# Down products with the tokens stationary and an accumulating scatter, in a layer of attention, pooling and 32 experts

**Trace summary.** How to read it: one execution, slowest core, us unless ns; L and a number is a source line. 1 busy time by engine, 2 the same in 40 slices (tenths; PEclk the granted TensorE clock), 3 DMA queues, 4 the chain that set the end, 5 groups by cost and what they waited for, 6 DMA issues and landing times. The chain is left out here.

```text
span 2525.5 us, 48860 instructions
## 1 busy us (share of the span) xinstructions
PE 2337.2 (93%) x16342; PEld 2181.6 (86%) x16342; DVE 1820.3 (72%) x2554; ACT 1490.4 (59%) x2229; POOL 556.2 (22%) x559
## 2 busy tenths in 40 slices
PE   7979999798699999999999999999999999999950
PEld 5767777687599999999999999999999999999950
DVE  4236766734687787888788788877777887777838
ACT  4133443411467777776777777676777776777622
POOL 0020211000222222232222223222222322222326
PEclk9978667698799999999999999999999999999975
DMA  3010000222687777788777777877777787777727
GB/s 129 9 35 17 17 0 0 73 105 78 217 258 243 250 251 245 254 261 257 234 253 252 247 253 255 262 238 251 250 251 245 253 263 245 243 252 256 256 74 278
DMA packets 439240, 493.13 MB, mean 195 GB/s; under 512 B 12385, under 2 KB 418401, under 8 KB 439169
## 3 DMA queue, kind: packets, MB, share of 16 engines
q1 hardware_dynamic: 422304, 433.90, 53.9%
q0 software_dynamic: 16896, 58.73, 6.2%
HBM read 463.23 MB, written 29.36 MB: 195 GB/s over the span
## 5 line engine op out<-in xcount | busy, mean ns | idle before, releaser
L1255 DVE TENSOR_TENSOR w_lo<-raw,w_hi 128x2048 fp32r<-128x2048 f32 x384 | 878.9, 2289 | 309.6 <-ACT w_hi L1170 278.5
L1402 PE MATMUL mm<-x_s,w_hi 128*128 128x320 f32 x4096 | 1068.5, 348 | 1.1 <-issue 1.1
L1404 PE MATMUL mm<-x_s,w_lo 128*128 128x160 f32 x4096 | 966.8, 236 | 0.0
L1404 PEld LDWEIGHTS mm<-x_s,w_lo 128*128 128x128 f32 x4096 | 784.5, 192 | 0.0
L1402 PEld LDWEIGHTS mm<-x_s,w_hi 128*128 128x128 f32 x4096 | 769.9, 188 | 2.6 <-issue 1.2
L1170 ACT ACTIVATE w_hi<-raw 128x2048 fp32r<-128x2048 f32 x384 | 732.1, 1907 | 7.5 <-PEq L860 7.1
L1402 PE MATMUL mm<-a_s,w_hi 128*128 128x320 f32 x2048 | 546.8, 351 | 0.0
L1404 PE MATMUL mm<-a_s,w_lo 128*128 128x160 f32 x2048 | 487.0, 238 | 0.0
L1404 PEld LDWEIGHTS mm<-a_s,w_lo 128*128 128x128 f32 x2048 | 397.3, 194 | 0.0
L1402 PEld LDWEIGHTS mm<-a_s,w_hi 128*128 128x128 f32 x2048 | 390.1, 191 | 0.9
L1127 POOL TENSOR_TENSOR sig<-gate,sig 128x320 f32<-128x320 f32 x128 | 244.0, 1906 | 433.3 <-ACT sig L1228 433.3
(11 more groups left out here) (211 smaller groups left out, 2879.7 us busy)
## 6 DMA issues: line engine op xcount, KB each, us to landing
raw<-in_w_gate_up SPq DMA_DIRECT2D x256, 1024.0 KB, 5.4
raw<-in_w_down SPq DMA_DIRECT2D x128, 1024.0 KB, 4.8
y_rows<-y_st POOLq DMA_DIRECT2D x32, 512.0 KB, 4.7
X<-in_x SPq DMA_DIRECT2D x8, 512.0 KB, 7.3
w_qk<-in_w_in SPq DMA_DIRECT2D x8, 512.0 KB, 4.7
w_raw<-in_w_out SPq DMA_DIRECT2D x8, 512.0 KB, 5.2
x<-in_x SPq DMA_DIRECT2D x8, 512.0 KB, 8.1
h_rows<-H SPq DMA_DIRECT2D x8, 512.0 KB, 2.6
```

The source lines that it names most:

```text
L1255: nc.vector.tensor_tensor(w_lo[c_ % SPLIT][:], raw[c_ % RAW][:], w_hi[c_ % SPLIT][:].bitcast(F32), ALU.subtract).then_inc(lo_done, 1)
L1402: nc.tensor.matmul(mm[t % BANKS][:, :, 0:width], hi_[:, ko, m * P:(m + 1) * P], in_s[:, ko, :, 0:width], start=ko == 0, stop=False)
L1404: ins = nc.tensor.matmul(mm[t % BANKS][:, 0, 0:width], lo_[:, ko, m * P:(m + 1) * P], in_s[:, ko, 0, 0:width], start=False, stop=ko == KO - 1)
```

**Starting point.**

| what | value |
|---|---|
| time, median of 3 runs | 2523.23 us (2523.14 to 2525.45) |
| the profiled execution's own time, its span | 2527.22 us, 2525.5 us |
| granted TensorE clock, mean of the span | 0.925 |
| busy share of the span: PE, DVE, ACT, POOL | 93%, 72%, 59%, 22% |
| 2400 to 2410 us, in the loop: PE, DVE, ACT busy | 10.00, 9.39, 6.17 us at clock 1.00 |
| 1500 to 1600 us: PE, DVE, ACT busy; DMA share | 100.00, 79.88, 72.51 us; 0.79 |
| L1200 ACT half<-mm, 160 columns | 387 ns each |
| L1301 DVE y_col<-mm,half, 160 columns | 319 ns each, x256 |
| L1519 DVE x<-Y,gates,x in 2460 to 2466 us | four in 5.24 us |
| 2460 to 2525 us: PE, DVE, POOL busy; rate of DMA | 0.00, 58.93, 40.94 us; 285 GB/s |

**Computes.**

```python
def moe_ffn(h, w_router, b_router, w_gate_up, b_gate_up, w_down, b_down):
    logits = hf @ w_router + b_router
    top_vals, top_idx = lax.top_k(logits, 4)          # 4 of 32 experts
    gates = jax.nn.softmax(top_vals, axis=-1)
    ...
    def expert_block(args):
        xb, e = args
        gu = xb @ w_gate_up[e] + b_gate_up[e]          # 1024 -> 2 x 1024
        gate = jnp.minimum(gu[:, :1024], 7.0)
        up = jnp.clip(gu[:, 1024:], -7.0, 7.0)
        act = gate * jax.nn.sigmoid(1.702 * gate) * (up + 1.0)
        return act @ w_down[e] + b_down[e]             # 1024 -> 1024
    y = lax.map(expert_block, (x_disp, block_expert)).reshape(n_pad, D)
    out = jax.ops.segment_sum(y * row_gate[:, None], row_token, num_segments=T)

# in the layer
x = x + moe_ffn(rms_norm(x, g_moe), ...)
out = rms_norm(x, g_final)
```

**Modification.** The down products change sides: the activations of the tokens are stationary and the weights move, 512 columns at a time, so the result has tokens on partitions. Each block does this for two sets, the 128 tokens of the first segment and the 32 of the second, always both. The list of a block carries the gates too, and ScalarE multiplies the result by them as it leaves PSUM. An indirect DMA with addition puts the rows into a buffer in memory that already holds the residual `x2` plus the gated down biases, which 16 products ahead of the loop form. Slots without a token go to spare rows behind the 1024. Down weights are loaded as blocks of 512 by 512. After the last block the buffer is read back and normalised.

```diff
 # GpSimd
+                def scatter(buf, s):
+                    nc.gpsimd.indirect_dma_start(
+                        out=acc_rows, out_offset=bass.IndirectOffsetOnAxis(ap=idx_cur[0:SEG[s], s:s + 1], axis=0),
+                        in_=buf[:], in_offset=None, compute_op=ALU.add).then_inc(y_out, 16)
 ...
+                for t in range(TT):
+                    until(x2_ok, 2 * t + 2)
+                    pool.dma_start(acc_rows[t * P:(t + 1) * P, :], x2[:, t, :]).then_inc(acc_in, 16)
 ...
+                    until(y_ok, 2 * b + 2)
+                    for s, buf in enumerate((y_main, y_ext)):
+                        scatter(buf, s)
                     if not last:
-                        head(b + 1)
+                        product(b + 1, 0)
                     until(y_out, 32 * b + 32)
                     pool.sem_inc(y_free, 1)
+                    if not last:
+                        take_list()
 # ScalarE
-                def y_rows_out(b, q):
 ...
+                def y_take(b, n):
+                    act.wait_ge(mm_done, TILES * b + MM_AHEAD + MC * (GU + 2 + n) + MC)
 ...
+                    nc.scalar.activation(y_ext[:, cols], mm[0:EXT, MC + n, :], ACT.Copy,
+                                         scale=gate_cur[0:EXT, 1:2]).then_inc(ext_read, 1)
+                    nc.scalar.activation(y_main[:, cols], dn[n][:], ACT.Copy, scale=gate_cur[:, 0:1]).then_inc(y_ok, 1)
 ...
+                        if c_ == CHUNKS - 1:
+                            y_take(b, 0)
+                        if c_ == CHUNKS:
+                            if not last:
+                                halves(b + 1, 0)
+                            y_take(b, 1)
 # TensorE
+                def chunk(b, c_, width):
 ...
+                    if c_ == 1:
+                        pe.wait_ge(ext_read, 2 * b + EXT_AHEAD)
 ...
+                def down(b, c_, part, ext):
+
+                    kh, n = divmod(c_ - GU, 2)
+                    hi_, lo_ = wide(w_hi[c_ % SPLIT]), wide(w_lo[c_ % SPLIT])
+                    pe.wait_ge(a_lo_ok, PC * b + part[-1] // MC + 1)
 ...
+                    for ko in part:
+                        high, low = a_s[:, ko, 0, 0:P], a_s[:, ko, 1, 0:P]
+                        nc.tensor.matmul(dn[n][:], high, hi_[:, ko % 4, :], start=ko == 0, stop=False)
+                        nc.tensor.matmul(dn[n][:], low, hi_[:, ko % 4, :], start=False, stop=False)
+                        ins = nc.tensor.matmul(dn[n][:], high, lo_[:, ko % 4, :], start=False, stop=ko == KO - 1)
+                    if part[-1] == 4 * kh + 3:
+                        if ext:
+                            dst = mm[0:EXT, MC + n, :]
 ...
+                            for ko in range(4 * kh, 4 * kh + 4):
+                                high, low = a_s[:, ko, 0, P:SLOTS], a_s[:, ko, 1, P:SLOTS]
+                                nc.tensor.matmul(dst, high, hi_[:, ko % 4, :], start=ko == 0, stop=False)
+                                nc.tensor.matmul(dst, low, hi_[:, ko % 4, :], start=False, stop=False)
+                                ins = nc.tensor.matmul(dst, high, lo_[:, ko % 4, :], start=False, stop=ko == KO - 1)
+                        ins.then_inc(mm_done, MC)
 ...
+                for t in range(TT):
+                    for n in range(2):
 ...
+                        nc.tensor.matmul(dn[n][:], gT[:, t * P:(t + 1) * P], k["bias_dn"][:, n * HALF:(n + 1) * HALF],
+                                         start=True, stop=True).then_inc(bias_full, 1)
 ...
+                    early, late = range(4, 6), range(6, 8)
+                    down(b, GU, range(4), ext)
+                    if not last:
+                        x_transposes(b + 1, (0, 1))
+                    down(b, GU + 1, range(4), ext)
+                    if not last:
+                        x_transposes(b + 1, (2,))
+                    for part in (early, late):
+                        for c_ in (GU + 2, GU + 3):
+                            down(b, c_, part, ext)
 # combine
+                for t in range(TT):
+                    sp.dma_start(X[:, t, :], acc_rows[t * P:(t + 1) * P, :]).then_inc(acc_back[t], 16)
```

More of the change, by code:

```diff
@@ L698, in _ @@
                     sp.dma_start(h_rows[t * P:(t + 1) * P, :], H[t % 2][:]).then_inc(h_out[t % 2], 16)
+                for a in range(T, ROWS, P):
+                    n = min(P, ROWS - a)
+                    sp.dma_start(h_rows[a:a + n, :], H[(TT - 1) % 2][0:n, :]).then_inc(spare_out, 16)
                 for stored in h_out:
                     sp.wait_ge(stored, 16 * TT // 2)
+                sp.wait_ge(spare_out, 16 * -(-SLOTS // P))
             @block.scalar
@@ L836, in route @@
         top_f = sb("top_f", [P, TT, K_])
-        ex, den, rden = sb("ex", [P, TT, K_]), sb("den", [P, TT]), sb("rden", [P, TT])
+        ex, den, rden = sb("ex", [P, TT, E_]), sb("den", [P, TT]), sb("rden", [P, TT])
+        rest = [sb(f"rest{i}", [P, TT, E_]) for i in range(2)]
         iota_e = sb("iota_e", [P, E_])
@@ L853, in route @@
         rp = ps("rp", [P, TT + 1, E_])
-        bp = [ps(f"bp{i}", [P, HALF]) for i in range(2)]
+        bp = ps("bp", [P, HALF])
         tp = ps("table", [P, 3, TABLE])
@@ L907, in _ @@
                 pe.wait_ge(b_in, 32)
-                for m in range(3 * D // P):
-                    ins = nc.tensor.transpose(bp[m // 16][:, (m % 16) * E_:(m % 16 + 1) * E_],
+                for m in range(2 * D // P):
+                    ins = nc.tensor.transpose(bp[:, m * E_:(m + 1) * E_],
                                               bias_rows[:, m * P:(m + 1) * P], k["ident"][0:E_, 0:E_])
@@ L975, in _ @@
                 nc.vector.tensor_scalar(diag[:, 2, :], k["ident"][:, 0:TABLE], row_c[:], None, ALU.mult).then_inc(diag_ok, 1)
-                done(nc.vector.tensor_tensor(where[:], rank[:], base[:, None, :].to_broadcast([P, TT, E_]), ALU.add))
-                for t in range(TT):
-                    mark(nc.vector.tensor_tensor(picked[:, t], hot[:, t], where[:, t, None, :].to_broadcast([P, K_, E_]), ALU.mult))
+                dve.wait_ge(ex_ok, 1)
+                done(nc.vector.tensor_tensor(ex[:], ex[:], mask[:], ALU.mult))
+                done(nc.vector.tensor_reduce(den[:], ex[:], AX.X, ALU.add))
+                done(nc.vector.reciprocal(rden[:], den[:]))
+                done(nc.vector.tensor_tensor(k["gates"][:], ex[:], rden[:, :, None].to_broadcast([P, TT, E_]), ALU.mult))
+                left = k["gates"]
+                for i in range(3):
+                    done(nc.vector.tensor_copy(k["gate_parts"][:, :, :, i], left[:]))
+                    if i < 2:
+                        done(nc.vector.tensor_tensor(rest[i][:], left[:], k["gate_parts"][:, :, :, i], ALU.subtract))
+                        left = rest[i]
                 dve.wait_ge(table_full, 1)
@@ L1021, in experts @@
         a_s = sb("a_s", [P, KO, 2, SLOTS], F32R)
-        half = [sb(f"half{i}", [P, SLOTS]) for i in range(BANKS)]
+        half = [sb(f"half{i}", [P, MC, SLOTS]) for i in range(2)]
         gate = [sb(f"gate{i}", [P, MC, SLOTS]) for i in range(2)]
@@ L1026, in experts @@
         glu = [sb(f"glu{i}", [P, MC, SLOTS]) for i in range(2)]
[L1027 to L1031, removed]
+        y_main, y_ext = sb("y_main", [P, D]), sb("y_ext", [EXT, D])
+        neg_slot = sb("neg_slot", [P, SLOTS], BF16)
+        slot_id = sb("slot_id", [P, 2])
         hot = sb("hot_slot", [P, TT, SLOTS], BF16)
[L1033 to L1038, removed]
+        token, idx_next, idx_cur = sb("token", [P, 2]), sb("idx_next", [P, 2], I32), sb("idx_cur", [P, 2], I32)
+        gate_next, gate_cur = sb("gate_next", [P, 2]), sb("gate_cur", [P, 2])
+        b_gu = sb("b_gu", [P, 2 * D // P])
+        mm = ps("mm", [P, BANKS, HALF])
+        dn = [ps(f"dn{i}", [P, HALF]) for i in range(2)]
+        xt = [ps(f"xt{i}", [P, HALF]) for i in range(2)]
+        LIST = 480
+        lists = xt[1][:, LIST:LIST + 16].rearrange("p (s n) -> p s n", s=2)
+        x2, gT = k["x2"], y_main[0:E_, :]
         hi_done, lo_done, mm_done = sem("hi_done"), sem("lo_done"), sem("mm_done")
@@ L1140, in body @@
                             gather(b + 2)
-                            until(hot_ok, b + 2)
-                            ranks(expert_of(b + 2), b + 2)
+                            columns(expert_of(b + 2), b + 2)
                     if not last:
-                        until(sum_ok, SUM_AHEAD + TILES * b + 2 * PC * MC)
+                        until(half_ok, GU_TILES * b + GU_TILES)
                         bias_gu(expert_of(b + 1))
[L1146 to L1150, removed]
+                    until(y_ok, 2 * b + 2)
+                    for s, buf in enumerate((y_main, y_ext)):
+                        scatter(buf, s)
                     if not last:
-                        head(b + 1)
+                        product(b + 1, 0)
                     until(y_out, 32 * b + 32)
                     pool.sem_inc(y_free, 1)
-                head(0)
+                    if not last:
```

(174 more changed lines are left out.)

302 lines of the change are left out of this document (113 added, 189 removed).

**After the run.** Change in run time: +3.5%.

The change makes the kernel slower: 2611.95 us (2610.84 to 2614.02, 4 runs) against 2523.24 us (2523.14 to 2525.45, 4 runs), a ratio of 1.035 with a 95% interval of 1.0332 to 1.0368. The profiled execution has a span of 2610.5 us against 2525.5 us, 85.0 us more.

| stretch | before | after | difference |
|---|---|---|---|
| start to the first expert product | 662.9 us | 681.5 us | +18.6 |
| first to last expert product | 1768.7 us (662.9 to 2431.6) | 1888.5 us (681.5 to 2570.0) | +119.8 |
| last expert product to the end | 93.9 us | 40.5 us | -53.4 |

A forecast was written before the change was run, and what follows sets the result against it. The prediction took TensorE to bound the expert loop and counted its instructions. From 2523 us it added 125 + 35 + 12 and took off 38, giving 2657 us; it predicted 2655 us, range 2615 to 2695.

The forecast's parts named there:

- down products and transposes of y, 32 blocks: Expert loop on TensorE: new down matmuls replace pairs and transposes of y, net +3.9 us a block, +125 us over 32.
- new wait of TensorE, 31 seams: Between blocks, chunk 1 waits for the 32 tokens' banks, which ScalarE reads late: some 1.2 us for 31 times, +35 us.
- start: Ahead of the first chunk: 16 float32 bias products with adds to x2 and a store of x2, about +12 us.
- end: After the loop: 32 gathers and gated sums go (75 us), loads, normalisation and stores take about 32, scatter lands later; -38 us.
- the count of what the change does to TensorE in a block: Expert loop: TensorE sets the pace, so its down products and transposes of y were counted before and after, +3.9 us a block.
- 96 matmuls at 0.227 us, 21.8 us: Down products of a block after the change: 48 for 128 tokens, 48 for 32, each with 512 moving columns.
- The 17.8 us for what they replace: A block's down products before: 64 pairs, 16.4 us, and four groups of transposes of y, 1.4 us in all.
- The way to a faster kernel that the forecast thought strongest: 32-token products run at half time or less, new wait stays hidden: about 2495 us; chance of faster 0.04.

**Why the prediction was right in its direction and too high in its size.**

The forecast was 2655 us in a range of 2615 to 2695, and slower with a chance of 0.95. The time is 2611.95 us, slower, but below the range.

The main cause of the slowdown, foreseen as such: with tokens stationary, a down product costs what its 512 moving weight columns cost, whether 128 or 32 tokens stand. The second set, for 32 tokens, is 48 of 96 matmuls of a block, each 0.23 us, as much as those of the first. With half of the second set's matmuls left out (768 in all), and nothing else changed, the kernel took 2428.07 us (one run) instead of 2611.95, and its expert products 178.2 us less, 0.232 us for each matmul. The whole second set thus costs about 356 us (an estimate), more than the net loss of 89 us.

The terms against the two traces. Those of the traces sum to 85.1 us, against 85.0 us between the spans:

| term | forecast | traces |
|---|---|---|
| down products and transposes of y, 32 blocks | +125 | 32 x (22.56 - 18.01) = +145.6 |
| gate and up products, with no transposes of y between them, 31 blocks | not in it | 31 x (32.87 - 33.05) = -5.6 |
| new wait of TensorE, 31 seams | +35 | +39.7 |
| transposes of the gathered rows, 31 blocks | not in it | 31 x (1.79 - 3.41) = -50.2 |
| six blocks stretched by a lower clock | not in it | -9.6 |
| start | +12 | +18.6 |
| end | -38 | -53.4 |

Against the forecast, the transposes, the clock and the end took off 75 us more, and the products, the wait and the start added 26 us more, so the errors partly cancelled. The gate and up products come from one block of each timeline: 4.17 + 8.26 + 20.62 us before, 13.55 - 1.28 + 20.60 us after, the 1.28 us being the wait. The forecast also started from 2523 us, where the traced execution of the kernel before took 2527.22.

- **The failed step was the count of what the change does to TensorE in a block.** It had the down products and the transposes of y, and took all else in the block as unchanged. But the change also issues the 16 transposes of the next block's rows in another order, the 8 of 128 rows apart from the 8 of 32 rows, where before they alternated. Alternating they took 3.41 us, apart 1.79 us. The kernel before with this order alone took 2455.51 us instead of 2527.16 us in the same set of runs (ratio 0.9717, interval 0.9701 to 0.9733). Its granted clock is 1.00 over the loop, where the kernel before has 0.99, with a dip behind the transposes in six blocks. So the change contains a gain of some 60 us (50.2 + 9.6) that has nothing to do with the down products. Without it the changed kernel would have taken about 2672 us (an estimate, 2611.95 + 59.8; it was not run), which is inside the range that was given.
- "96 matmuls at 0.227 us, 21.8 us" a block was right in mechanism and a little small: the trace has 22.56 us. The 17.8 us for what they replace (64 pairs and four groups of transposes) were 18.01.
- The Trainium skill, page "TensorE: Matmul & The Clock Gate", section "Back-to-back issue gap", gives N/2.4 + 2.5 ns for an isolated gap, 216 ns for 512 columns. The traces have 227 ns in the output projection and 22.56 us / 96 = 235 ns in the down products, so they agree with it to a tenth. The same section's sustained 131 ns is not seen here: the starts of such products in the loop are nowhere less than 0.22 us apart.
- The new wait of TensorE for ScalarE's copy, "some 1.2 us for 31 times", was right in mechanism and size: 1.28 us each, 39.7 us (31 times 1.2 is 37 us, and the sum used 35). With the copy put ahead of the halves of chunk 0 the kernel took 2569.61 us, 42.3 us less, with no wait left.
- The start was sized at 12 us and is 18.6. The 16 float32 products of bias keep TensorE busy for 27.7 us (648.1 to 675.8 us), one every 1.71 us at a granted clock of 0.50, while VectorE's adds of 0.69 us run beside them; the transposes of the first block queue behind. Without the products and their adds the kernel took 2590.08 us, and the way from the first token list to the first expert product fell from 36.5 to 17.1 us, 19.4 us less. In the kernel before that way is 19.1 us, so 17.4 of the 18.6 us lie on it and 1.2 us ahead of it.
- The end was sized at 38 us and is 53.4. The forecast gave the combination 32 us in place of 75, and some 5 us to a scatter that lands later than the old store. In the trace the combination takes 25.4 us from its first load (2585.1 to 2610.5), with a tile normalised every 1.8 us, and the first load comes 15.1 us behind the last product, where the first gather came 18.8 us behind it (2431.6 to 2450.4).
- The accumulating scatter itself cost TensorE nothing: in the loop TensorE waits for ScalarE's copy alone. The scatter of the 128 rows lands in a median of 6.2 us and that of the 32 in 5.0, and GpSimd waits 51.6 us in all for them (31 times, 4.4 us at most). The Trainium skill, page "DMA: Bandwidth & Descriptors", section "Rules for kernel authors", warns that nothing guards the bytes between an accumulating DMA's read and its write, and asks for a wait on the earlier one's semaphore. That is GpSimd's wait between blocks, and the trace shows that it is cheap here; a run without it was not tried. The two scatters of a block go to different rows and have no wait between them.
- The way to a faster kernel that the forecast thought strongest, products with 32 stationary columns at half price or less, is refuted by the same 0.232 us.

**What to carry to other kernels.**

Look at what a small remainder costs on either side. The 32 tokens cost the full width of the weights when they stood, 48 matmuls of 0.232 us or 11.1 us a block. When they moved they were 96 of the 480 columns of a pair, some 3.3 us of 16.5 a block if a pair's time goes by its columns (an estimate; no run left them out of the kernel before). When a rewrite is judged, compare every instruction that shares the bound engine, in its order too, and try each harmless part alone: here the whole change cost 3.5%, while its reordered transposes alone gained 2.8% on the kernel before. Before reading a bank late, look at what the consumer's queue holds ahead of that read: one swap of two calls on ScalarE was worth 42 us.

**What the runs showed of the hardware that was not expected.**

Float32 transposes with 128 and with 32 rows in turn take 3.41 us for 16, 0.213 us each; the same 16 with the 8 of a kind together take 1.58 us, 0.099 us each. With the alternating order TensorE's granted clock also fell for a short while in six of 31 blocks, each time right behind the transposes (0.66 in a slice of 5 us, a mix of its levels of 1.2 and 2.4 GHz, and 0.50 in a slice of 1 us within it). Each of these blocks was 1.6 us longer. With the grouped order the windows from 700 to 2300 us have 1.00, and none of the traces of the five kernels with that order has a stretched block. Why alternation costs this much, and why the clock fell in six blocks and not in the others, was not tested.
